# Twelve first tiles of the h projection run contraction-outermost beside the adaLN tiles

## The chip, the cores and the metric

The kernel runs on all 8 NeuronCores of one Trainium2 chip. Every core works through the same program; most of the weights stream through every core, and the last part of the model is divided by tokens (32 of 256 per core). The metric is the device time in microseconds (us) of the slowest core for one execution. The profile is that of core 7 where nothing else is said.

## What is computed

The reference is two transformer blocks over 256 tokens of width 2048. Only the beginning of the first block matters here:

```python
c_act = jax.nn.silu(c)
mod = c_act @ w_ada + b_ada                 # (1, 2048) @ (2048, 6144)
shift, scale, gate = jnp.split(mod, 3, axis=-1)
h = rms_norm(x, norm1_w) * (1.0 + scale) + shift          # 256 x 2048
proj = h @ w_in + b_in
(q, k, v, o, z_a, i_pre, f_pre, u, b_gate, c_gate, z_b, g_a, g_b) = jnp.split(proj, ...)
...
h_b = b_gate * causal_depthwise_conv(c_gate * u, conv_w)
y_b = (h_b * jax.nn.silu(z_b)) @ w_proj_b
```

So every channel of h needs its shift and its scale, and each of them is a product of the one vector `c_act` with 2048 weights. After that come the mLSTM half, the merge, and the second block; the change does not touch their arithmetic.

## The kernel before

**Tiles.** All weights are cut into tiles of 128 output columns by 2048 rows of contraction, 1 MB each in f32, laid out as 16 blocks (KT = 16) of 128 x 128. `tile_list` writes down the order of all tiles by hand, and every engine follows it. SP loads tile n into one of five raw slots as soon as the tile that held the slot is done (L428). ScalarE copies the tile to a rounded type, `w_hi` (L857, `prepare`), with three such buffers; VectorE subtracts to get the remainder `w_lo` in place of the raw tile (L1279). TensorE then computes each block k as three products, hi x hi, hi x lo and lo x hi (L486 to L488, `unit`): the weights are the stationary operand with 128 columns, h the moving one with 256 columns. `tile_done` counts finished tiles and `tile_evac` counts results that were copied out; tile n uses one of four PSUM banks, n % 4.

**The adaLN stage.** The first 32 tiles are shift and scale (`FIRST_ADA`, shift k and scale k in turn). Here the conditioning vector is the stationary operand (`cact_parts`, two columns hi and lo) and the weights are the moving one with 128 columns. Every other tile is "one": rounded and split, 32 products (L493, L492, L495). The others are "plain": unsplit f32, 16 products of two passes each (L483). Each ends as a row of 128 numbers, which ScalarE copies to `rows` (L870), TensorE turns into a column (L522, `fold`), and ScalarE puts into `mod` (L878). Meanwhile ScalarE squares x (L961, during tiles 4 to 7), VectorE sums the squares (L1338), one product adds them over partitions (L559, after tile 11), and VectorE scales x by the reciprocal root (L1341, L1342). `H_PARTS` says after which tiles a quarter of h is made: `scales`, `first_h` (L949, rounds h) and `rest_of_h` (L1311, L1314, the remainder).

**The h tiles.** Then come 16 column blocks j of four tiles, u, c, b and zb, each over all 16 blocks of h. The first tile waits for h by quarters. After block j = 0 come the gate rows, 48 small products (`gate_rows`); at j = 1 `second_rows`, and VectorE's `first_gates`, which works out the mLSTM gates. With each of the first twelve blocks goes one more adaLN tile ("summed": VectorE sums it first, L529 is its one product). VectorE mixes u and c by the convolution and multiplies with b and zb (`branch`).

After this follow the products of the branch, the eight heads of the mLSTM, the merge and the second block.

## Time and profile before

| | |
|---|---|
| median of three timed runs | 2127.03 us (2125.48 to 2129.43) |
| span of the profiled execution, slowest core | 2122.7 us |
| spans of the eight cores | 2111.8 to 2122.7 us |
| TensorE busy, of the span | 86% |
| VectorE, ScalarE busy | 63%, 43% |
| chain of work that ended last, TensorE's share | 76% |
| mean granted TensorE clock of core 7 | 0.930 |
| first product of h tile u of block j = 3 | 212.40 us |

The profile is one execution, and the times are others; the median is 4.3 us above the span, for what lies before the first and behind the last instruction and for the scatter from one execution to the next. The busy times are averages over stages with different limits: the adaLN stage takes the first 130 us or so, the projections of h follow at once.

### The profile page before, as it was taken

How to read it: one execution, taken by the hardware profiler on the slowest of the kernel's cores; microseconds unless marked ns; L12 is line 12 of the kernel's file. 1: busy time of each engine (PE TensorE's matmuls, PEld its weight loads, DVE VectorE, ACT ScalarE, POOL GpSimd, SP SyncE). 2: the span in 40 equal slices, each digit the busy share in tenths (PEclk: the TensorE clock that was granted, in tenths of full speed). 3: DMA queues.
4: the chain of work that ended last, by engine and by line, in shares of the span. 5: the costliest groups of instructions: out<-in, count | busy, mean ns of one | idle time of the engine just before them, and what ended most of it. 6: DMA issues, size and time to landing. Idle time of an engine off the chain costs nothing.

```text
span 2122.7 us, 35556 instructions; the slowest of 8 cores (2111.8 to 2122.7 us)
## 1 busy us (share of the span) xinstructions
PE 1833.7 (86%) x15804; PEld 1777.4 (84%) x15804; DVE 1330.9 (63%) x1339; ACT 915.1 (43%) x1085; POOL 124.7 (6%) x113
## 2 busy tenths in 40 slices
PE   6999999999999999999999999979999878883001
PEld 5789999999999999999999999968898878782000
DVE  3667878855444455555557675676566575846977
ACT  4543433444343455555544344545655573631000
POOL 3000000000000000000000000000000000014820
PEclk9999999999999999999999999999999988886555
DMA  9975666665555445445445666534444365788997
GB/s 307 309 240 188 225 233 221 217 214 182 179 180 184 172 161 168 168 159 168 170 159 191 209 218 235 183 120 132 131 157 158 120 217 181 255 294 295 340 337 250
DMA packets 60457, 436.64 MB, mean 206 GB/s; under 512 B 6896, under 2 KB 7536, under 8 KB 7664
## 3 DMA queue, kind: packets, MB, share of 16 engines
q1 hardware_dynamic: 50208, 364.53, 50.6%
q0 software_dynamic: 9216, 67.11, 9.3%
q10 hardware_dynamic: 880, 2.71, 0.4%
q8 instruction: 125, 2.05, 0.4%
q14 instruction: 28, 0.23, 0.0%
HBM read 434.07 MB, written 0.26 MB: 205 GB/s over the span
## 4 chain that ended last, share of the span: by engine, by line
PE 76%; DVE 8%; DMA 7%; ACT 4%; POOL 3%; issue 2%; SPq 0%; DVEq 0%; POOLq 0%; ACTq 0%
PE bank L486 20%; PE bank L488 20%; PE bank L487 20%; DMA arena<-in_peer_v,arena 5%; PE bank L483 3%; DVE w_lo L1279 3%; POOL arena L1901 2%; PE bank L493 2%; ACT w_hi L857 2%; PE bank L492 2%; DMA arena<-in_w_ada 1%; DMA arena<-in_w_in 1%; PE bank L745 1%; DMA arena<-in_w_query 1%; PE bank L522 1%
## 5 line engine op out<-in xcount | busy, mean ns | idle before, releaser
L1279 DVE TENSOR_TENSOR w_lo<-arena,w_hi 128x2048 fp32r<-128x2048 f32 x304 | 694.2, 2290 | 472.1 <-ACT w_hi L857 468.8
L486 PE MATMUL bank<-h_hi,w_hi 128*128 128x256 f32 x3008 | 865.8, 288 | 20.9 <-DVE w_lo L1279 10.2
L487 PE MATMUL bank<-h_lo,w_hi 128*128 128x256 f32 x3008 | 854.5, 284 | 0.0
L488 PE MATMUL bank<-h_hi,w_lo 128*128 128x256 f32 x3008 | 854.4, 284 | 0.0
L486 PEld LDWEIGHTS bank<-h_hi,w_hi 128*128 128x128 f32 x3008 | 580.7, 193 | 27.6 <-issue 17.8
L857 ACT ACTIVATE w_hi<-arena 128x2048 fp32r<-128x2048 f32 x304 | 579.5, 1906 | 31.5 <-DMA arena<-in_w_ada 18.8
L487 PEld LDWEIGHTS bank<-h_lo,w_hi 128*128 128x128 f32 x3008 | 580.9, 193 | 0.3
L488 PEld LDWEIGHTS bank<-h_hi,w_lo 128*128 128x128 f32 x3008 | 580.3, 193 | 0.0
L866 ACT ACTIVATE arena<-bank,par 128x256 f32<-128x256 f32 x144 | 68.5, 475 | 396.1 <-PE bank L488 395.8
L833 PE MATMUL bank<-arena,same_token 128*32 128x512 f32 x8 | 6.1, 927 | 174.7 <-DVE arena L1812 174.7
L833 PEld LDWEIGHTS bank<-arena,same_token 128*32 128x32 f32 x8 | 1.2, 157 | 179.2 <-issue 177.8
L486 PE MATMUL bank<-branch_hi,w_hi 128*128 128x256 f32 x512 | 144.9, 283 | 0.0
L487 PE MATMUL bank<-branch_lo,w_hi 128*128 128x256 f32 x512 | 144.9, 283 | 0.0
L488 PE MATMUL bank<-branch_hi,w_lo 128*128 128x256 f32 x512 | 144.9, 283 | 0.0
L493 PE MATMUL bank<-w_hi,own_parts 128*72 128x128 f32 (+1 forms) x832 | 122.2, 237 | 13.9 <-DVE own_parts L1289 7.9
L493 PEld LDWEIGHTS bank<-w_hi,own_parts 128*72 128x72 f32 (+1 forms) x832 | 112.1, 149 | 17.5 <-DVE own_parts L1289 8.8
L492 PE MATMUL bank<-w_lo,own_parts 128*36 128x128 f32 (+1 forms) x780 | 111.2, 234 | 0.0
L1875 POOL TENSOR_TENSOR arena<-arena,masks 128x256 f32<-128x256 f32 x16 | 11.6, 734 | 1685.2 <-ACT arena L1031 1062.1
L486 PEld LDWEIGHTS bank<-branch_hi,w_hi 128*128 128x128 f32 x512 | 98.3, 192 | 0.0
L487 PEld LDWEIGHTS bank<-branch_lo,w_hi 128*128 128x128 f32 x512 | 98.3, 192 | 0.0
L488 PEld LDWEIGHTS bank<-branch_hi,w_lo 128*128 128x128 f32 x512 | 98.3, 192 | 0.0
L492 PEld LDWEIGHTS bank<-w_lo,own_parts 128*36 128x36 f32 (+1 forms) x780 | 92.5, 119 | 0.2
(366 smaller groups left out, 2245.0 us busy)
## 6 DMA issues: line engine op xcount, KB each, us to landing
arena<-in_w_in SPq DMA_DIRECT2D x216, 1024.0 KB, 5.1
arena<-in_w_ada SPq DMA_DIRECT2D x48, 1024.0 KB, 8.1
arena<-in_w_out SPq DMA_DIRECT2D x32, 1024.0 KB, 6.3
arena<-in_w_pb SPq DMA_DIRECT2D x16, 1024.0 KB, 5.0
arena<-in_w_pa SPq DMA_DIRECT2D x16, 1024.0 KB, 5.9
arena<-in_w_query SPq DMA_DIRECT2D x16, 1024.0 KB, 16.4
arena<-in_x ACTq DMA_DIRECT2D x1, 2048.0 KB, 17.2
arena<-in_x SPq DMA_DIRECT2D x1, 2048.0 KB, 13.7
```

The lines of the kernel that those rows point to most:

```text
L483: ins = mm(bank[0:m, 0:P], operand[:, k, :], raw[s][:, k, :], start=first, stop=last)
L486: mm(bank[:, 0:T], wh, hi[:, k, :], start=first, stop=False)
L487: mm(bank[:, 0:T], wh, lo[:, k, :], start=False, stop=False)
L488: ins = mm(bank[:, 0:T], wl, hi[:, k, :], start=False, stop=last)
L492: mm(bank[0:m // 2, 0:P], operand[:, k, 0:m // 2], wl, start=False, stop=False)
L493: ins = mm(bank[0:m, 0:P], operand[:, k, :], wh, start=first, stop=last)
L522: ins = mm(bank[:, T:T + by.shape[1]], src[0:by.shape[0], 0:P], by, start=True, stop=True)
L745: ins = mm(banks[4][:, q * P:(q + 1) * P], dC[:, q, :], dD[:, q, :], start=True, stop=True)
L857: fn(w_hi[m % HI][:, :, :], raw[SLOT[m]], ACT.Copy).then_inc(rounded, 1)
L866: fn(dst, ended(tag, i)[:, 0:T], func, **kw).then_inc(tile_evac, 1)
L1279: v.tensor_tensor(w_lo[s][:, :, :], raw[s], w_hi[m % HI][:, :, :].bitcast(F32), ALU.subtract).then_inc(split, 1)
L1901: nc.gpsimd.indirect_dma_start(gathered[b], None, table, bass.IndirectOffsetOnAxis(ap=idx[:, i:i + 1], axis=0)).then_inc(g_landed[b], 16)
```

## The change

- The shift and scale tiles are now all of one kind, "column": rounded and split, with the weights as the stationary operand and `cact_parts` (2 columns) as the moving one (`column_tile`), so that the result is a column at once. Rows and folds are gone from this stage; VectorE adds the hi and lo columns and the bias straight from PSUM (`scale_and_shift`). Scale k comes before shift k.
- h is made block by block, 16 times, as soon as scale k and shift k are known (`round_h`, `split_h`).
- The twelve tiles u, b, c, zb of j = 0, 1, 2 leave the list of tiles. They are loaded in eight steps of two contraction blocks (`load_wave`, three transfers per step, 1.5 MB together, in pieces of 1 KB), rounded and split with 3072 columns at a time, and multiplied contraction-outermost (`wave`): step k adds block k of h to all twelve results, which lie in banks 0 to 5. After step 15 ScalarE copies them out (`WAVE_EVACS`).
- The sum of squares of x is now taken on TensorE, 16 products ahead of all else.
- The h tiles of the list start at j = 3 (`WAVE`). The gate rows move from j = 0 to j = 3, `first_gates` and `second_rows` from j = 1 to j = 4, and the summed adaLN tiles from j = 0..11 to j = 4..15.
- `BANK` replaces n % 4. Some semaphores are merged.

```diff
-FIRST_ADA = [i for k in range(KT) for i in (k, KT + k)]
+FIRST_ADA = [i for k in range(KT) for i in (KT + k, k)]
+WAVE = 3
+WAVE_TILES = 4 * WAVE
+WAVE_K = 2
+WAVE_STEPS = KT // WAVE_K
+WAVE_EVACS = [4 * j + t for j in range(WAVE) for t in range(3)] + [4 * j + 3 for j in range(WAVE)]
...
-    for n, i in enumerate(FIRST_ADA):
-        add("ada", i, "ada", i, "plain" if n % 2 else "one")
-    for j in range(KT):
+    for i in FIRST_ADA:
+        add("ada", i, "ada", i, "column")
+    for j in range(WAVE, KT):
         for tag in ("u", "c", "b", "zb"):
             add(tag, j, "in", IN1[tag] + j, "full")
-        if j < KT - LATE_ADA:
-            add("ada", 32 + j, "ada", 32 + j, "summed")
+        if j > WAVE:
+            add("ada", 28 + j, "ada", 28 + j, "summed")
...
+BANK = [6 + n // 2 % 2 if n < FIRST else (7, 6)[n - FIRST] if n < FIRST + 2 else n % BANKS for n in range(NT)]
...
+            def load_wave(step):
+                if step >= 2:
+                    sp.wait_ge(wave_done, step - 1)
+                tiles = a["w_in"][IN1["u"]:IN1["ga"]].rearrange("(t j) p k c -> p t j k c", j=KT)
+                for j in range(WAVE):
+                    sp.dma_start(wave_raw[step % 2][:, 4 * j:4 * j + 4, :].rearrange("p t (k c) -> p t k c", c=P),
+                                 tiles[:, :, j, WAVE_K * step:WAVE_K * (step + 1), :]).then_inc(wave_landed[step % 2], 16)
             for n in range(NT):
+                if n < FIRST and n % 4 == 2:
+                    load_wave(n // 4)
...
+            def column_tile(n):
+                s, f = SLOT[n], n % HI
+                pe.wait_ge(split, SPLIT_NO[n] + 1)
+                o = bank_of(n)[:, 2 * n:2 * n + 2]
+                for k in range(KT):
+                    mm(o, w_hi[f][:, k, :], cact_parts[:, k, :], start=k == 0, stop=False)
+                    ins = mm(o, w_lo[s][:, k, :], cact_parts[:, k, :], start=False, stop=k == KT - 1)
+                ins.then_inc(tile_done, 1)
+            def wave(k):
+                step, at = divmod(k, WAVE_K)
+                cols = slice(at * P, (at + 1) * P)
+                pe.wait_ge(h_split, k + 1)
+                pe.wait_ge(wave_split, step + 1)
+                for w in range(WAVE_TILES):
+                    o = banks[w // 2][:, w % 2 * T:(w % 2 + 1) * T]
+                    wh, wl = wave_hi[step % 2][:, w, cols], wave_lo[step % 2][:, w, cols]
+                    mm(o, wh, h_hi[:, k, :], start=k == 0 and w % 2 == 0, stop=False, skip_group_check=True)
+                    mm(o, wh, h_lo[:, k, :], start=False, stop=False, skip_group_check=True)
+                    ins = mm(o, wl, h_hi[:, k, :], start=False, stop=k == KT - 1, skip_group_check=True)
...
+            for k in range(KT):
+                if k % 4 == 0:
+                    pe.wait_ge(squares, k // 4 + 1)
+                ins = mm(banks[5][:, 0:T], ones[:, :], x_squares[:, k, :], start=k == 0, stop=k == KT - 1)
+            ins.then_inc(ss_ready, 1)
             pe.wait_ge(cond_split, 1)
-            for t, i in enumerate(FIRST_ADA):
-                tile("ada", i, cact[:, :].unsqueeze(2) if PLAIN[NO["ada", i]] else cact_parts)
...
+            for k in range(KT):
+                for n in (2 * k, 2 * k + 1):
+                    column_tile(n)
+                if k:
+                    wave(k - 1)
+            wave(KT - 1)
```

On ScalarE and VectorE each step k now holds the roundings and splits of two tiles, `scale_and_shift`, `round_h` and `split_h` for block k - 1, and in every other step the rounding and split of a wave block.

How the instructions stand on **TensorE** in the adaLN stage of before, where a split tile ends, an unsplit one follows and the next split one begins (`rows` holds the row to be turned; a word in brackets names what the instruction waits for):

```order
L493 MATMUL bank<-w_hi_59,cact_parts 2x128
L522 MATMUL bank<-ones,rows 128x1 [waits rows_ready]
L483 MATMUL bank<-arena,cact 1x128 [waits slot0_landed,tile_evac]
L483 MATMUL bank<-arena,cact 1x128 x15
L522 MATMUL bank<-ones,rows 128x1 [waits rows_ready]
L493 MATMUL bank<-w_hi_58,cact_parts 2x128 [waits split,tile_evac]
```

And after, at the same engine where two adaLN tiles end and the first wave step begins:

```order
L598 MATMUL bank<-cact_parts,w_hi_58 128x2
L599 MATMUL bank<-cact_parts,w_lo_52 128x2
L611 MATMUL bank<-h_hi,wave_hi_71 128x256 [waits wave_split,h_split]
L612 MATMUL bank<-h_lo,wave_hi_71 128x256
L613 MATMUL bank<-h_hi,wave_lo_69 128x256
```

The results are 128 x 2 where they were 2 x 128: the weights have moved to the stationary side. Between each two adaLN tiles and the next two there now stand the 36 products of a wave step.

The beginning of **ScalarE**'s program before (L857 rounds a tile, L870 and L878 take a row and a column of adaLN):

```order
L857 ACTIVATE w_hi_58<-arena 128x2048 [waits slot0_landed]
L857 ACTIVATE w_hi_60<-arena 128x2048 [waits slot2_landed]
L870 ACTIVATE rows<-bank 2x128 [waits tile_done]
L878 ACTIVATE mod<-bank,par 128x1 [waits folded]
L870 ACTIVATE rows<-bank 1x128 [waits tile_done]
L857 ACTIVATE w_hi_59<-arena 128x2048 [waits tile_done,slot4_landed]
```

And after (L1015 rounds a tile, L1022 a wave block, L1028 a block of h; L1037 squares x, L1041 is the root):

```order
L1015 ACTIVATE w_hi_58<-arena 128x2048 [waits slot0_landed]
L1037 ACTIVATE arena<-arena 128x1024 [waits x_in]
L1037 ACTIVATE arena<-arena 128x1024 x3
L1015 ACTIVATE w_hi_59<-arena 128x2048 [waits slot1_landed]
L1041 ACT_TABLE_LOAD
L1041 ACTIVATE arena<-bank,eps_col 128x256 [waits ss_ready]
L1022 ACTIVATE wave_hi_71<-arena 128x3072 [waits wave0_landed]
L1015 ACTIVATE w_hi_60<-arena 128x2048 [waits slot2_landed]
```

The squares of x and the root have moved from the stage's middle to its beginning, ahead of the rounding of the third tile.

## Rows read from the trace of the kernel before

**Rows 1.** First line of the page: the whole execution

```profile
span 2122.7 us, 35556 instructions; the slowest of 8 cores (2111.8 to 2122.7 us)
```

**Rows 2.** Busy us by stretch: length, PE, PEld, DVE, ACT, POOL; granted clock, DMA share, GB/s

```profile
100.00:120.00 20.00, 19.97 (x218) 16.22 (x217) 10.03 (x10) 10.18 (x22) 0.00 (x0) 1.00 0.99 317
```

**Rows 3.** Timeline of TensorE (start us, us, what) around the start of tile u3

```profile
198.82 0.36 PE L486 MATMUL bank<-h_hi,w_hi 128*128 128x256 f32 x1 [2.99 <-DVE w_lo L1279]
212.40 0.36 PE L486 MATMUL bank<-h_hi,w_hi 128*128 128x256 f32 x1
212.60 0.28 PE L487 MATMUL bank<-h_lo,w_hi 128*128 128x256 f32 x1
212.72 0.28 PE L488 MATMUL bank<-h_hi,w_lo 128*128 128x256 f32 x1
```

**Rows 4.** Timeline of TensorE: one split adaLN tile and one unsplit tile

```profile
41.27 0.22 PE L493 MATMUL bank<-w_hi,cact_parts 128*2 128x128 f32 x1
43.13 0.22 PE L493 MATMUL bank<-w_hi,cact_parts 128*2 128x128 f32 x1
43.59 3.65 PE L483 MATMUL bank<-arena,cact 128*1 128x128 f32 x32
```

**Rows 5.** Timeline of TensorE on core 0: 128-column loads, 32 columns streamed

```profile
1792.90 0.38 PE L680 MATMUL bank<-arena 128*128 128x32 f32 x2 [1.78 <-DVE arena L1615]
1794.46 0.39 PE L681 MATMUL bank<-arena 128*128 128x32 f32 x2
1796.70 0.61 PE L680 MATMUL bank<-arena 128*128 128x32 f32 x2
1798.40 0.61 PE L680 MATMUL bank<-arena 128*128 128x32 f32 x2
```

**Rows 6.** Groups by form, weight loads: count, busy us, mean ns

```profile
L487 PEld LDWEIGHTS bank<-h_lo,w_hi 128*128 128x128 f32 x3008 | 580.9, 193 | 0.3
L667 PEld LDWEIGHTS bank<-arena 128*128 128x128 f32 x16 | 2.4, 190 | 0.2
L493 PEld LDWEIGHTS bank<-w_hi,cact_parts 128*2 128x2 f32 x256 | 23.2, 91 | 20.0 <-issue 16.1 <-DVE w_lo L1279 1.9 <-ACT mod L878 1.8
```

**Rows 7.** Timeline of TensorE, core 7: h products at the low clock

```profile
1449.39 0.41 PE L486 MATMUL bank<-h_hi,w_hi 128*128 128x256 f32 x1
1450.03 0.41 PE L486 MATMUL bank<-h_hi,w_hi 128*128 128x256 f32 x1
```

**Rows 8.** DMA queues in 0 to 60 us (packets, MB, share); x (KB, us to landing)

```profile
q1 hardware_dynamic: 2155, 15.77, 79.4%
q10 hardware_dynamic: 880, 2.71, 14.9%
arena<-in_x ACTq DMA_DIRECT2D x1, 2048.0 KB, 17.2
```

**Rows 9.** Groups by form, 0 to 140 us: count, busy us, mean ns, idle before

```profile
L1279 DVE TENSOR_TENSOR w_lo<-arena,w_hi 128x2048 fp32r<-128x2048 f32 x19 | 43.6, 2295 | 55.1 <-ACT w_hi L857 55.0
L857 ACT ACTIVATE w_hi<-arena 128x2048 fp32r<-128x2048 f32 x20 | 38.1, 1903 | 21.3 <-DMA arena<-in_w_ada 18.8 <-DMA arena<-in_w_in 2.5
L949 ACT ACTIVATE h_hi<-arena,mod,w1s 128x256 fp32r<-128x256 f32 x16 | 8.3, 588 | 1.4 <-DVE w1s L1300 1.4
L964 ACT ACT_TABLE_LOAD x1 | 1.3, 1283 | 0.0
L1341 DVE RECIPROCAL arena<-arena 128x256 f32<-128x256 f32 x1 | 1.7, 1746 | 0.0
L1342 DVE TENSOR_TENSOR arena<-arena 128x4096 f32<-128x4096 f32 x1 | 4.4, 4425 | 0.0
```

**Rows 10.** Busy time by stretch on core 0, PEclk the granted clock

```profile
1794.00:1796.00 2.00, 2.00 (x17) 2.00 (x17) 0.85 (x2) 0.00 (x0) 0.00 (x0) 0.82 0.86 328
1798.00:1800.00 2.00, 2.00 (x10) 2.00 (x11) 0.00 (x0) 0.38 (x1) 0.00 (x0) 0.50 0.00 0
```

**Rows 11.** Busy time by stretch on core 7

```profile
1451.00:1453.00 2.00, 2.00 (x15) 2.00 (x15) 1.11 (x3) 1.12 (x1) 0.82 (x2) 0.75 0.00 0
```

More of the change, by code:

```diff
@@ L135 @@
 SUMMED = [kind == "summed" for *_, kind in TILES]
-FOLDED = [kind not in ("full", "summed") for *_, kind in TILES]
+FOLDED = [kind not in ("full", "summed", "column") for *_, kind in TILES]
 FOLD_NO = [sum(FOLDED[:n]) for n in range(NT + 1)]
@@ L141 @@
 RAW, HI, BANKS = 5, 3, 4
+FIRST = len(FIRST_ADA)
+BANK = [6 + n // 2 % 2 if n < FIRST else (7, 6)[n - FIRST] if n < FIRST + 2 else n % BANKS for n in range(NT)]
+BANK_BEFORE = [max((m for m in range(FIRST, n) if BANK[m] == BANK[n]), default=None) for n in range(NT)]
 EXTRA = 4
@@ L396, in build, with bank_of, evacuated @@
         N_PARAMS = 5
+        def bank_of(n):
+            return banks[BANK[n]]
+        def evacuated(engine, n):
+            engine.wait_ge(tile_evac, n - FIRST + 1)
         def b3(ap, n):
@@ L459, in weights_of @@
             def weights_of(n):
-                if n >= BANKS:
-                    pe.wait_ge(tile_evac, n - BANKS + 1)
+                if n >= FIRST:
+                    if BANK_BEFORE[n] is not None:
+                        evacuated(pe, BANK_BEFORE[n])
+                    elif BANK[n] < WAVE_TILES // 2:
+                        pe.wait_ge(wave_evac, 1 + max(WAVE_EVACS.index(2 * BANK[n] + m) for m in range(2)))
                 if PLAIN[n]:
@@ L470, in unit @@
                 s, f = SLOT[n], n % HI
-                bank = banks[n % BANKS]
+                bank = bank_of(n)
                 if k == 0 and not early(n - 1):
@@ L510, in fold @@
                 pe.wait_ge(rows_ready, FOLD_NO[n] + 1)
-                src, bank = rows[:, FOLD_NO[n] % 2, :], banks[n % BANKS]
+                src, bank = rows[:, FOLD_NO[n] % 2, :], bank_of(n)
                 if kind == "turned":
@@ L515, in fold @@
                 else:
-                    if tag == "ada":
-                        by = ones[0:1 if kind == "plain" else 2, 0:1]
-                    elif kind == "plain":
+                    if kind == "plain":
                         by = ident[0:OWN, 0:OWN]
@@ L563, in _ @@
+            wave(KT - 1)
             h = (h_hi, h_lo)
-            for j in range(KT):
+            for j in range(WAVE, KT):
                 for tag in ("u", "c", "b", "zb"):
-                    tile(tag, j, h, ahead=(h_split, 4) if j == 0 and tag == "u" else None)
-                    if j == 1 and tag == "u":
+                    tile(tag, j, h)
+                    if j == WAVE + 1 and tag == "u":
                         second_rows(1)
-                if j < KT - LATE_ADA:
-                    summed_tile(NO["ada", 32 + j])
-                if j == 0:
+                if j > WAVE:
+                    summed_tile(NO["ada", 28 + j])
+                if j == WAVE:
@@ L1317, in _, with split_tile @@
[L1317 to L1323 removed]
+            v.tensor_scalar(scale_bias[:, :], cols("bada", 2 * KT)[:, KT:2 * KT], 1.0, None, ALU.add)
+            def split_tile(n):
+                split_to[0] = n + 1
+                dve.wait_ge(rounded, ROUND_NO[n] + 1)
+                v.tensor_tensor(w_lo[SLOT[n]][:, :, :], raw[SLOT[n]], w_hi[n % HI][:, :, :].bitcast(F32),
+                                ALU.subtract).then_inc(split, 1)
@@ new lines, in _ @@
+            for k in range(KT):
+                split_tile(2 * k)
+                if k:
+                    scale_and_shift(k - 1)
+                split_tile(2 * k + 1)
+                if k == 0:
+                    dve.wait_ge(rms_ready, 1)
+                    link(v.reciprocal(start_rms, start_rms))
+                    for q in range(4):
+                        part = slice(4 * q, 4 * q + 4)
+                        v.tensor_tensor(x_first[:, part, :], x_first[:, part, :], b3(start_rms, 4),
+                                        ALU.mult).then_inc(xr_ready, 1)
+                if k:
+                    split_h(k - 1)
+                if k == 2:
```

252 lines of the change are left out of this document (140 added, 112 removed).

## Prediction

> **What bounds the kernel now.** I read the spans first [rows 1], then the busy time by stretch, because the change touches only the program's first tenth. In 100 to 120 us [rows 2] the 16 DMA engines are busy 0.99 of the time at 317 GB/s and TensorE 19.97 of 20 us, while ScalarE and VectorE are half idle. So the adaLN stage runs at the rate at which 1 MB tiles arrive, and TensorE has been given just enough work to fill it. Behind that stage TensorE alone sets the pace: products of the h tiles follow each other every 0.12 us (212.60 to 212.72) without a gap [rows 3]. The thought of the change is to give the first stage work of the second. What decides is therefore whether TensorE has time to spare there, and in the changed kernel that hangs on what one adaLN tile costs it.
>
> The mark for the comparison is the first product of tile u3, at 212.40 us [rows 3]. From there on both kernels do the same, except that the changed one has three things still ahead of it: the gate rows (48 products, 48 x 0.12 = 5.8 us), the wait of 2.99 us that stands at 198.82 [rows 3], and three summed tiles of two passes each (3 x 2 x 0.111 = 0.7). To break even it has to reach u3 at 212.4 - 5.8 - 3.0 - 0.7 = 202.9 us. Whatever it is later than that, the whole program is later, as TensorE works on without slack. The execution shown has a span of 2122.7 us [rows 1]; the median of the timed runs, 2127.03, is 4.3 us more, for what lies around the span, and I add the difference to the median.
>
> **The adaLN tiles (the dearest edit).** Until now the weights stream through TensorE as the moving operand: 32 products of a tile that is split take 1.86 us for 31 steps (41.27 to 43.13), 0.060 each, and a tile that is not split takes 3.65 us [rows 4]. The change turns this around. Each product now loads 128 columns of weights as the stationary operand and streams two columns past them, 32 products a tile, 1024 in all. The bare streaming is next to nothing, so a product costs its weight load. The nearest rows are 128-column loads with only 32 columns behind them: at the high clock 14 passes take 1.56 us (1792.90 to 1794.46), 0.111 each; at the low clock 8 passes take 1.70 us (1796.70 to 1798.40), 0.2125 each [rows 5]. Those operands are plain f32 and these are rounded ones, but the recorded load is the same, 193 and 190 ns, and a load of two columns is 91 [rows 6]. I take 0.111 and 0.2125 as the ends; the far lower bound is 0.060, if the load hid entirely.
>
> **The wave.** 16 steps of 12 x 3 = 36 products with 256 columns, 576 in all. They are the products that the twelve tiles cost anyway, 0.12 each at the high clock [rows 3] and (1450.03 - 1449.39) / 3 = 0.213 at the low one [rows 7].
>
> **The start.** The sum of squares moves ahead of every adaLN tile, so the first h now waits for x. It lands 17.2 us after an issue in the first 2 us [rows 8], at about 18.6. ScalarE squares it in 4 pieces of half a tile, about 0.95 us each by its 1.90 for a tile [rows 9]; TensorE sums 16 blocks from 19.6 on, two passes each of 256 columns, at twice 3.65 / 32 = 0.114 us [rows 4], so 7.3 us at the high clock and 14.6 at the low one, ending between 27 and 34; I take 30. The table load (1.28) and the root (as L949, 0.59) follow, the reciprocal 1.75, the product with x 4.4, the split of the first wave block (one and a half tiles, 3.4) and that of adaLN tile 2 (2.3) [rows 9]: 43.8 us. Until then TensorE can do tiles 0 and 1 and no more, because the rounding of tile 2 is queued on ScalarE behind the wait for that sum, and its split on VectorE behind the one for the root. With the ends of the sum and some slack on either side this is 40 to 50 us.
>
> **The sum.** From 43.8 us on stand 30 tiles, 960 products, and 576 of the wave. At the high clock (2.4 GHz, a granted clock of 1.0) 960 x 0.111 + 576 x 0.12 = 175.7, u3 at 219.5, 16.6 us later than the mark: 2143.6 us. At the low clock (1.2 GHz, 0.5) 960 x 0.2125 + 576 x 0.213 = 326.7, u3 at 370.5, 167.6 later: 2294.6 us. So the clock decides more than all else.
>
> **Which clock.** On core 0 the granted clock falls in 1794 to 1796 (0.82 on average) and is 0.50 in 1798 to 1800, although TensorE and its weight loads are busy 2.00 of 2.00 us in both [rows 10]; the work there is the 128-column loads with 32 columns behind them, and some with 128 [rows 5]. In the changed kernel two adaLN tiles in a row are 64 such loads with two columns behind them, 7 us or more with the array nearly empty, and then 36 dense products, under which the clock came back from 0.50 elsewhere (0.75 on average in 1451 to 1453, in the dense h products that begin ahead of it) [rows 7, 11]. I read from this that loads do not hold the clock up, that it falls in each pair of adaLN tiles and rises in each wave step, and I take half of either kind at either level: 960 x 0.162 + 576 x 0.1665 = 251.4. u3 starts at 295.2, 92.3 us later: 2127.0 + 92.3 = **2219.3 us**, my forecast.
>
> The Trainium skill (TensorE: Matmul & The Clock Gate, section "Why this matters for your kernels") has it that a TensorE kept busy without a break gets and keeps the full clock. The rows above disagree for this kind of work; by the rule the time would be that of the first rival.
>
> **What I cost at nothing, and its cover.** Per step of h ScalarE has two roundings (3.8), one block of h (0.6) and half a wave rounding (1.4), 5.8 us; VectorE two splits (4.6), half a wave split (1.7) and about 1 us of h, 7.3 [rows 9]. TensorE needs 64 x 0.111 + 36 x 0.12 = 11.4 us even at the high clock, and h of step k is made while it does the next two tiles. If that cover went, each step would add the block of h and its split, some 2 us, 16 times. The transfers: the SP queue took 79.4% of 16 x 60 us for 15.77 MB, 48.3 us per MB; the ScalarE queue took 143 us, of which x takes 101 at that rate, so its 0.61 MB in small packets cost 69 us per MB [rows 8]. The 24 wave transfers move 12.6 MB in pieces of 1 KB: with 33.6 MB of adaLN tiles that is (33.6 x 48.3 + 12.6 x 69 + 143) / 16 = 164 us for the stage, 9.7 per step, below 11.4. They are issued by SP in the row of tile loads and wait for an earlier wave; the tile load behind them is needed more than a step later. The twelve evacuations on ScalarE run beside tiles u3 and c3, which use banks 6 and 7 and do not wait for them. The merged semaphores and the tail of the program cost nothing.
>
> **Rivals.** First, the clock holds: 2143.6 us, from 2140 with a start at 40. For it speaks that the wave is dense; against it [rows 10]. Second, the weight load hides or streams faster for rounded operands: at 0.060 a product the engine would be done at 43.8 + 57.6 + 69.1 = 170.5, and the transfers would set the end: 166 us, and about 14 more for rounding, split, h and two wave steps of the last tile, u3 at 180 and 23 us earlier, 2104 us. It decides below (202.9 - 43.8 - 69.1) / 960 = 0.094 us a product. Against it speak the equal loads in [rows 6]. The Trainium skill (the same page, section "Weight-path perf modes — Fast Weight Load (FWL) and DoubleRow") says that a faster load is on for 128 weights of a type other than FP32; if the rounded type counted as such, this rival would hold, and the 193 ns here speak against it. Third, the clock stays low almost throughout: 2294.6 us.
>
> **How the numbers follow.** Forecast 0.65, the clock holds 0.18, the load is cheap 0.09, the clock always low 0.08. The forecast's own range goes from a quarter of the products at the low level (175.7 + 37.8 = 213.5 of work, 2181 us) to three quarters of them (289.0 of work, 2257 us, and 2263 with a start at 50). The range of 8 in 10 takes in the first rival as well, from 2139 to 2263. Faster by over 0.2% (about what a measurement of this kernel can tell from no change) needs the second rival: 0.09. Within 0.2% lies only the best edge of the first: 0.03. Slower: 0.88.
>
> **What would show it.** In the changed profile the adaLN products should follow each other every 0.11 us or more, and twice that in stretches where the granted clock is 0.5; the slices up to 300 us should show the clock well under 1.0 with TensorE busy, and DMA well under its present share. u3 should start near 295. A spacing near 0.06, or DMA busy at 0.99 up to the end of the stage, would prove me wrong towards faster; a granted clock of 1.00 throughout would give the first rival; and a TensorE idle for long after 45 us would mean that the chain which makes h, and not TensorE, sets the pace.

## The result, and the profile after

The changed kernel takes 2223.47 us (median of three executions, 2222.59 to 2232.21) beside 2128.23 us for the kernel before in the same runs: a ratio of 1.0456, 95% interval 1.0433 to 1.0479. Executions in which the cores of one die ran at a lower clock than the others and took longer, such as one of this kernel with 2263.34 us, are left out of every time and ratio below, and a kernel of which only two executions were left has no ratio. A ratio is estimated together with its interval and differs a little from the quotient of two medians. The profiled execution of the changed kernel took 2222.59 us. The forecast was 2219.3 us. The views below are of the slowest core of each run, which is core 1 for the changed kernel.

The page of the changed kernel (first line; then busy tenths of TensorE, the granted clock and the share of the DMA engines in 40 slices of 55.5 us):

```profile
span 2220.9 us, 35522 instructions; the slowest of 8 cores (2201.1 to 2220.9 us)
...
PE   4999999999999999999999999988999878884000
...
PEclk7667699999999999999999999988999989787555
DMA  8556635666655554444444666643444346688997
```

The span grew by 98 us over [rows 1], and it is all at the front: in the second to fifth slice TensorE is busy nine tenths or more, its clock is granted at six or seven tenths, and the DMA engines stand at five or six tenths where they were at 0.99 [rows 2]. Busy time by stretch says the same in numbers (length; busy us of PE, PEld, DVE, ACT, POOL; granted clock, DMA share, GB/s). A granted clock between 0.50 (1.2 GHz) and 1.00 (2.4 GHz) is an average over time at either level:

```profile
60.00:80.00 20.00, 20.00 (x123) 20.00 (x123) 12.39 (x17) 8.88 (x5) 0.00 (x0) 0.67 0.48 170
100.00:120.00 20.00, 20.00 (x110) 20.00 (x109) 10.79 (x10) 8.72 (x6) 0.00 (x0) 0.59 0.71 243
120.00:140.00 20.00, 20.00 (x142) 20.00 (x141) 6.56 (x10) 2.77 (x3) 0.00 (x0) 0.78 0.64 152
300.00:320.00 20.00, 20.00 (x169) 20.00 (x169) 14.58 (x27) 9.45 (x11) 0.00 (x0) 1.00 0.39 124
```

TensorE is the bound of the stage now. In these rows it has no idle moment, and it gets 110 to 142 products done in 20 us where the h products behind the stage make 169. Stretches of one us show the pattern of the clock inside one step (two column tiles until 83.3, a wave step until 89.6, then the next pair):

```profile
80.00:81.00 1.00, 1.00 (x6) 1.00 (x6) 0.14 (x1) 0.00 (x0) 0.00 (x0) 0.50 0.92 328
...
87.00:88.00 1.00, 1.00 (x8) 1.00 (x7) 1.00 (x2) 0.00 (x0) 0.00 (x0) 0.63 0.00 0
...
89.00:90.00 1.00, 1.00 (x12) 1.00 (x10) 0.29 (x1) 0.00 (x0) 0.00 (x0) 1.00 0.00 0
...
93.00:94.00 1.00, 1.00 (x11) 1.00 (x11) 0.00 (x0) 0.65 (x1) 0.00 (x0) 1.00 0.95 87
94.00:95.00 1.00, 1.00 (x10) 1.00 (x9) 0.00 (x0) 1.00 (x1) 0.00 (x0) 0.79 0.93 93
```

In this step the clock comes back while the wave's 256-column products run, is still at 1.00 some four us into the column tiles that follow, and falls among them. The timeline of TensorE has the two marks of the prediction, the first product of adaLN tile 2 and the first of u3 (L527), and between them the two spacings of column products:

```profile
54.10 0.37 PE L598 MATMUL bank<-cact_parts,w_hi 128*128 128x2 f32 x1 [12.22 <-DVE w_lo L1391]
...
80.06 0.35 PE L599 MATMUL bank<-cact_parts,w_lo 128*128 128x2 f32 x1
80.27 0.35 PE L598 MATMUL bank<-cact_parts,w_hi 128*128 128x2 f32 x1
...
89.99 0.25 PE L598 MATMUL bank<-cact_parts,w_hi 128*128 128x2 f32 x1
90.10 0.25 PE L599 MATMUL bank<-cact_parts,w_lo 128*128 128x2 f32 x1
...
299.46 0.28 PE L527 MATMUL bank<-h_hi,w_hi 128*128 128x256 f32 x1
```

A column product takes 0.21 us at 0.50 and 0.11 at 1.0. u3 starts at 299.5, 96.6 us behind the break-even of 202.9; the profiled time is 95.6 us above 2127.03. Nothing is given back or lost later. Tile 2 starts at 54.1, after a wait of 12.2 us. The timeline of ScalarE shows what was late:

```profile
45.70 2.76 ACT L1022 ACTIVATE wave_hi<-arena 128x3072 fp32r<-128x3072 f32 x1 [14.44 <-DMA arena<-in_w_in]
49.69 1.91 ACT L1015 ACTIVATE w_hi<-arena 128x2048 fp32r<-128x2048 f32 x1 [1.23 <-DMA arena<-in_w_ada]
```

ScalarE stood 14.4 us at the rounding of the wave's first block, and the rounding of tile 2 is the row behind it. In all it waited seven times for a block up to u3 (groups of waits: us in total, times, longest), but only that first wait reached TensorE:

```profile
PE bank L623 <- ACT arena L1037: 21.0, 1, 21.0
PE bank L598 <- DVE w_lo L1391: 12.2, 1, 12.2
...
ACT wave_hi L1022 <- DMA arena<-in_w_in: 57.6, 7, 14.4
```

### The profile page after: what moved, and what is told of

Its sections match the earlier page's. It is cut to its first block, busy times and chain, and to the rows that moved or that the text cites. A ratio compares the mean times of both kernels' runs of the same rounds, so it can differ in the third digit from the quotient of the medians.

```text
span 2220.9 us, 35522 instructions; the slowest of 8 cores (2201.1 to 2220.9 us)
## 1 busy us (share of the span) xinstructions
PE 1925.1 (87%) x15770; PEld 1887.6 (85%) x15770; DVE 1368.9 (62%) x1410; ACT 932.6 (42%) x1033; POOL 121.3 (5%) x113
## 4 chain that ended last, share of the span: by engine, by line
PE 78%; DMA 7%; DVE 7%; ACT 3%; POOL 3%; issue 2%; SPq 0%; DVEq 0%; POOLq 0%; ACTq 0%
PE bank L527 19%; PE bank L529 18%; PE bank L528 18%; DMA arena<-in_peer_v,arena 4%; PE bank L599 3%; PE bank L598 3%; POOL arena L2024 2%; DMA arena<-in_w_in 2%; DVE w_lo L1368 2%; PE bank L611 2%; PE bank L612 1%; PE bank L613 1%; PE bank L524 1%; PE bank L534 1%; ACT w_hi L928 1%
## 5 line engine op out<-in xcount | busy, mean ns | idle before, releaser
L1368 DVE TENSOR_TENSOR w_lo<-arena,w_hi 128x2048 fp32r<-128x2048 f32 x276 | 629.9, 2290 | 397.6 <-ACT w_hi L928 396.0
L527 PE MATMUL bank<-h_hi,w_hi 128*128 128x256 f32 x2816 | 810.4, 288 | 18.2 <-DVE w_lo L1368 10.3
L529 PE MATMUL bank<-h_hi,w_lo 128*128 128x256 f32 x2816 | 799.7, 284 | 0.0
L528 PE MATMUL bank<-h_lo,w_hi 128*128 128x256 f32 x2816 | 799.7, 284 | 0.0
L527 PEld LDWEIGHTS bank<-h_hi,w_hi 128*128 128x128 f32 x2816 | 543.3, 193 | 25.4 <-issue 18.6
L528 PEld LDWEIGHTS bank<-h_lo,w_hi 128*128 128x128 f32 x2816 | 543.3, 193 | 0.3
L928 ACT ACTIVATE w_hi<-arena 128x2048 fp32r<-128x2048 f32 x276 | 525.7, 1906 | 10.3 <-DMA arena<-in_w_in 3.1
L598 PE MATMUL bank<-cact_parts,w_hi 128*128 128x2 f32 x512 | 141.5, 291 | 12.2 <-DVE w_lo L1391 12.2
L527 PE MATMUL bank<-branch_hi,w_hi 128*128 128x256 f32 x512 | 144.9, 283 | 0.0
L599 PE MATMUL bank<-cact_parts,w_lo 128*128 128x2 f32 x512 | 143.7, 295 | 0.0
L598 PEld LDWEIGHTS bank<-cact_parts,w_hi 128*128 128x128 f32 x512 | 128.7, 251 | 12.3 <-DVE w_lo L1391 12.3
L599 PEld LDWEIGHTS bank<-cact_parts,w_lo 128*128 128x128 f32 x512 | 129.9, 254 | 0.0
## 6 DMA issues: line engine op xcount, KB each, us to landing
arena<-in_w_in SPq DMA_DIRECT2D x24, 512.0 KB, 13.1
```

Source lines behind the costliest of these rows:

```text
L527: mm(bank[:, 0:T], wh, hi[:, k, :], start=first, stop=False)
L528: mm(bank[:, 0:T], wh, lo[:, k, :], start=False, stop=False)
L529: ins = mm(bank[:, 0:T], wl, hi[:, k, :], start=False, stop=last)
L598: mm(o, w_hi[f][:, k, :], cact_parts[:, k, :], start=k == 0, stop=False)
L599: ins = mm(o, w_lo[s][:, k, :], cact_parts[:, k, :], start=False, stop=k == KT - 1)
L928: fn(w_hi[m % HI][:, :, :], raw[SLOT[m]], ACT.Copy).then_inc(rounded, 1)
```

## The experiments

The theory is the prediction's: a column tile is a row of 128-column loads with almost nothing (2 columns) behind them, which at full clock costs nearly twice what the moving form costs, and under which the clock falls besides. The rivals that were tested are that any load, or the alternation, pulls the clock down; that the wave is the loss and not the tiles; and that transfers set the end anyway.

**256 columns behind each load.** The two columns are repeated so that there are 256 to stream; all else is as in the changed kernel.

```diff
-                o = bank_of(n)[:, 2 * n:2 * n + 2]
+                o = bank_of(n)[:, n % 2 * T:n % 2 * T + 256]
...
-                    mm(o, w_hi[f][:, k, :], cact_parts[:, k, :], start=k == 0, stop=False)
+                    c = cact_parts[:, k:k + 128, :].rearrange("p a b -> p (a b)")
+                    mm(o, w_hi[f][:, k, :], c, start=k == 0, stop=False)
...
```

> The changed kernel, but each product of a column tile streams 256 columns behind its load of 128 instead of 2. Only the two columns of the scale or the shift are used; the other 254 are sums that nobody reads, so the arithmetic is larger and nothing else changes. Theory (what streams behind a load decides the clock): the granted clock stays at 1.0 through the stage, a column product takes .12 us as a product of the wave does, although it has 128 times the columns; the 960 products from tile 2 on take 115 us and the wave's 576 take 69, so the first product of u3 starts at 54 + 115 + 69 = 238 us instead of 299.5 and the time falls by 61 us to about 2166. Rival (the loads, or the share of time that the engine is occupied, decide the clock, and 2 columns are as good as 256): the clock stays near .7, the time stays at 2228 or above, since a product of 256 columns at the low level takes .213 as well.

Measured: 2181.43 us, ratio 1.0255 [1.0194, 1.0317] (the interval of a ratio stands in brackets from here on); 2174.82 us in the profiled execution, u3 at 254.2. Stretches (columns as above) and TensorE's timeline and waits:

```profile
60.00:80.00 20.00, 20.00 (x169) 20.00 (x168) 17.58 (x23) 9.39 (x6) 0.00 (x0) 1.00 0.51 169
200.00:220.00 20.00, 12.39 (x90) 12.19 (x89) 11.27 (x9) 10.79 (x6) 0.00 (x0) 0.83 0.77 209
```

```profile
67.89 0.28 PE L600 MATMUL bank<-cact_parts,w_lo 128*128 128x256 f32 x1
68.01 0.28 PE L599 MATMUL bank<-cact_parts,w_hi 128*128 128x256 f32 x1
```

```profile
PE bank L599 <- DVE w_lo L1395: 27.5, 6, 14.7
```

128 times the streamed work makes the kernel faster. The loads, their number and the order are the same; the clock is 1.00 where TensorE does not wait, 169 products fit into 20 us, and a column product takes 0.12. So the loads do not bring the clock down by themselves: the same loads go with a clock that falls to 0.50 when 2 columns stream behind each, and with 1.00 when 256 do. Of the 61 us expected 45 came. Of the waits, 27.5 us in all, 14.7 are the start (tile 2 came at 51.3) and 12.8 are five later ones that the changed kernel does not have; where the longest of these stands, from 200 to 220 us, the clock was at 0.83 on average. These waits and the clock around them are the rest. The next two runs say what is waited for.

**The wave's first block later.**

```diff
-                if n < FIRST and n % 4 == 2:
-                    load_wave(n // 4)
+                if n == 5 or 2 < n < FIRST and n % 4 == 2:
+                    load_wave(n // 4 if n > 5 else 0)
...
-                if k % 2 == 0:
+                if k == 1 or k and k % 2 == 0:
                     round_wave(k // 2)
```

> The changed kernel, but the first block of the wave is loaded behind tile 4 instead of between tiles 1 and 2, and rounded one step later, behind h's first block. Theory (ScalarE waited 14.4 us for that block with tile 2's rounding queued behind it, and TensorE waited 12.2 us for tile 2): tile 2's first product moves from 54.1 to about 44 us, all that follows moves with it, and the time falls by about 10 us to 2218. Rival (the transfers, not their order, set when tile 2 is there, or the wave's first block is then late for its own products): tile 2 or the first product of the wave waits as long, the time stays within 3 us of 2228.

Measured: 2208.58 us, ratio 1.0372 [1.0295, 1.0449]; profiled 2211.24, u3 at 288.9, 10.6 earlier. TensorE's waits up to 330 us are down to one row:

```profile
PE bank L623 <- ACT arena L1037: 19.8, 1, 19.8
```

The wait for tile 2, which now starts at 40.7, is gone, and all that follows has moved with it: 10.6 us at u3, 11.4 in the profiled time. The start stall was the block's place in two queues (SyncE's loads and ScalarE's roundings), not the amount to be moved.

**Both at once.** The two edits above together.

> Both separate repairs of the changed kernel at once: 256 columns behind each load of a column tile (254 of the sums are not used), and the first block of the wave behind tile 4. Theory (the start stall and the clock are two independent terms): tile 2 starts at about 44 us instead of 59, the clock stays at 1.0, u3 starts at 240 to 245 instead of 254.3 and the time is about 2168; it is still slower than the kernel before by 40 us, which is the column form at full clock. Rival (with the clock held, transfers bind, so an earlier start only makes the next block late): u3 stays at 250 or later, the time at 2178 or more.

Measured: 2176.11 us, ratio 1.0235 [1.0210, 1.0260]; profiled 2176.11, u3 at 258.3.

```profile
PE bank L599 <- DVE w_lo L1395: 22.8, 5, 7.3
...
PE bank L612 <- DVE wave_lo L1402: 5.9, 1, 5.9
...
ACT wave_hi L1023 <- DMA arena<-in_w_in: 62.1, 8, 13.9
```

The rival held for u3 (250 or later); the time is 2 us below the 2178 that it named. Tile 2 started at 39.3, which is 12 us earlier than with 256 columns alone (51.3 there, and not the 59 that the expectation has), but these came back as waits further on: 5.9 us ahead of the first wave step and up to 7.3 ahead of later tiles, behind a ScalarE that stood 62 us for wave blocks. With the clock at 1.00 away from the waits, the blocks of the wave are the next bound, and the change still loses 2.3%.

**No wave.** The 32 column tiles alone, then all 16 column blocks (the code for the wave is taken out, `WAVE = 0`).

> The changed kernel without the wave: the 32 column tiles alone, then all 16 column blocks of u, c, b, zb as in the kernel before. It separates the two halves of the change. Theory (2 columns behind each load let the clock fall, and the wave is what raises it in between): without the wave the clock stays at .50 through all 32 column tiles, 960 products x .213 = 205 us from tile 2 at 44, then u0 to the end of zb2 12 x 48 x .12 = 69 us: u3 at 318 us and the time near 2128 + 115 = 2243, more than with the wave. Rival (the alternation between tiles and wave, or the wave's transfers, upset the clock and the order): the products run at .111, 107 us, u3 at 220 and the time near 2145.

Measured: 2248.24 us, ratio 1.0533 [1.0453, 1.0612]; profiled 2272.26, which is 24 us above the median of the four.

```profile
40.00:60.00 20.00, 20.00 (x95) 20.00 (x96) 11.08 (x19) 6.71 (x5) 0.00 (x0) 0.50 0.46 157
220.00:240.00 20.00, 20.00 (x95) 20.00 (x95) 7.71 (x10) 3.92 (x3) 0.00 (x0) 0.50 0.44 156
260.00:280.00 20.00, 20.00 (x171) 19.44 (x170) 10.53 (x12) 8.31 (x8) 0.00 (x0) 1.00 0.55 188
```

The kernel before starts the same product, the first of u0, here:

```profile
129.02 0.39 PE L486 MATMUL bank<-h_hi,w_hi 128*128 128x256 f32 x1
```

Column tiles alone run at 0.50 in the stretches shown, on all eight cores, and with half of the DMA engines' time unused. u0 starts at 251.2 (44 + 205 = 249 was expected), 122 us behind the kernel before, and the time is 119 us behind it. From 260 to 280 us, under h products, the clock is at 1.00. So in the changed kernel it was the wave under which the clock rose; without it the loss is larger by all executions, 2239.92 us and more beside 2232.21 and less, although the intervals of the two ratios overlap.

**The wave's products among the column products.** The same products as in the run with the late block, one by one in between.

```diff
-                for n in (2 * k, 2 * k + 1):
-                    column_tile(n)
-                if k:
-                    wave(k - 1)
...
+                for at, pair in enumerate(pairs):
+                    next(pair)
+                    for _ in range(9 * (at + 1) // 8 - 9 * at // 8):
+                        next(products, None)
```

> The changed kernel with the first block late (2210 us, u3 at 288.9) and the same products, but the wave's products stand one by one among those of the column tiles (nine behind every sixteen), with h's block two steps back instead of one. The number of loads and of streamed columns is unchanged; only the pattern is. In the changed kernel the clock falls inside each pair of column tiles and rises inside each wave. Theory A (the level follows the run of short products, so no run, no fall): the clock holds at 1.0, 960 x .111 + 576 x .12 = 176 us, u3 at 220 to 230, the time near 2146. Theory B (the mean work behind the loads decides, and it is too little): .50 throughout the mixed part, (960 + 576) x .213 = 327 us, u3 at 350 to 375 and the time near 2280. Between the two, at 2200 to 2220, the pattern would be indifferent.

Measured: 2322.47 us, ratio 1.0928 [1.0882, 1.0974]; profiled 2328.28, u3 at 410.6.

```profile
80.00:100.00 20.00, 20.00 (x95) 20.00 (x95) 4.49 (x6) 2.51 (x2) 0.00 (x0) 0.50 0.04 8
380.00:400.00 20.00, 20.00 (x96) 20.00 (x96) 2.62 (x3) 0.30 (x1) 0.00 (x0) 0.50 0.18 61
```

```profile
PE bank L598 <- DVE w_lo L1400: 44.9, 6, 13.0
...
ACT wave_hi L1031 <- DMA arena<-in_w_in: 125.5, 8, 25.2
```

```profile
90.70 0.21 PE L598 MATMUL bank<-cact_parts,w_hi 128*128 128x2 f32 x1
90.77 0.35 PE L599 MATMUL bank<-cact_parts,w_lo 128*128 128x2 f32 x1
90.98 0.56 PE L613 MATMUL bank<-h_hi,wave_hi 128*128 128x256 f32 x1
```

The same 1600 products go with a clock of 0.50 in the whole of the mixed part when they are mixed, and of about 0.7 on average when they stand in blocks. Theory B held for the clock. Its 2280 us lacked another 45 us that TensorE of the slowest core, shown here, waits for tiles, while ScalarE waits 125 for blocks, which in this order are used up a step later. On core 0, which waits 4.7 us for tiles, u3 starts at 367.7, between the 350 and 375 of that theory. So the amount of work over the stage does not fix the clock. What the changed kernel has above 0.50, it owes to the wave's products standing together.

**The adaLN tiles turned back, the wave kept.** The tiles get the form that half of them had before (kind "one": two columns loaded, 128 columns of weights streaming, rows, a fold).

```diff
-        add("ada", i, "ada", i, "column")
+        add("ada", i, "ada", i, "one")
...
                 if k:
+                    take_rows("ada", k - 1, 2)
+                    take_folded(2 * k - 2)
+                    take_folded(2 * k - 1)
                     round_h(k - 1)
```

> The changed kernel with its wave and its order, but the 32 adaLN tiles turned back: the two columns of the conditioning are loaded, the 128 columns of weights stream behind them, and the result comes as two rows that a fold turns into a column (as every second tile of the kernel before does). Theory (the column form is the loss, the wave is not): a tile takes 32 x .060 = 1.9 us in place of 3.6 to 6.8, the clock holds, the stage's PE work is 32 x 1.9 + 576 x .12 = 131 us, and the transfers (51.4 MB that took 59.8% of 300 us, 179 us) bind instead; u3 starts at 190 to 205 us and the time is 2115 to 2130, level with the kernel before. Rival (the wave with its short transfers and its place between tiles is the loss): u3 stays at 280 or later, the time at 2205 or more.

Measured: 2199.3 us (profiled) and 2187.6, u3 at 277.0. This lies between the two sides, 3 us short of the 280 that the rival named for u3, and 72 us behind the theory. Stretches and waits:

```profile
60.00:80.00 20.00, 19.75 (x224) 18.88 (x221) 15.84 (x19) 12.16 (x15) 0.00 (x0) 1.00 0.67 202
80.00:100.00 20.00, 8.24 (x99) 7.87 (x97) 6.20 (x6) 6.67 (x8) 0.00 (x0) 0.84 0.84 249
```

```profile
PE bank L563 <- ACT rows L937: 86.1, 9, 15.6
...
ACT wave_hi L1020 <- DMA arena<-in_w_in: 79.4, 8, 12.8
```

Where TensorE has work it makes 224 products in 20 us at a clock of 1.00, beside 123 in the same stretch of the changed kernel. But every second step it then stands: its folds wait for rows that ScalarE copies, and ScalarE stands at the rounding of a wave block. The column form is a loss on TensorE, as the theory has it, and taking it away uncovers another one that was hidden behind it: the wave does not get its blocks in time.

**Rounding the blocks one step later.** The run before, with the first block late and each block rounded a step later.

> The run with the adaLN tiles turned back gained only 15 to 20 us, since TensorE waited 86 us in nine places for the rows that ScalarE copies, and ScalarE stood 79 us at the rounding of the wave's blocks, ahead of those copies, for a block that is only asked for when the block two before it is used up. This kernel is that run with the wave's blocks rounded one step later (behind the next step's rows and h) and the first block loaded behind tile 4. Theory (the stall is ScalarE's order, and behind it lies the loop of a two-buffer wave: 12 us to land, 2.8 to round, 3.4 to split, against 20 us of products between its use): the waits fall below 30 us, a pair of steps takes 20 to 22 us in place of 27, u3 starts at 225 to 235 us in place of 277 and the time is about 2150. Rival (the column form is the whole loss, so a form whose products are short should bring the stage below the kernel before): u3 at 190 to 205, time 2130 or less. Second rival (the blocks' landing time is the whole bound and the order is indifferent): u3 within 10 us of 277, time 2195 or more.

Measured: 2199.73 us (profiled) and 2191.32, u3 at 276.2: the second rival's side for u3 and on either side of its 2195 in time, but not for its reason, since the wait moved. The last row is SyncE's (SPq): how long it stood at the load of a block for the block's buffer.

```profile
PE bank L563 <- ACT rows L937: 74.3, 8, 16.2
...
ACT w_hi L1013 <- DMA arena<-in_w_ada: 80.4, 14, 18.0
...
SPq L463 <- PE bank L607: 99.5, 6, 21.7
```

**The blocks on GpSimd's queue.** The run before, with the blocks asked for by GpSimd.

```diff
-                    sp.dma_start(wave_raw[step % 2][:, 4 * j:4 * j + 4, :]...
+                    nc.gpsimd.dma_start(wave_raw[step % 2][:, 4 * j:4 * j + 4, :]...
```

> The run with turned adaLN tiles and late rounding did not lose the stall, it moved it: ScalarE now stands 80 us for adaLN tiles (14 times), and u3 stayed at 276. SyncE asks for the wave's blocks and the adaLN tiles in one order, so a block that waits for its buffer holds back the adaLN tiles behind it. Here the wave's blocks are asked for by GpSimd, which is idle from 18 us on, and SyncE's queue holds adaLN tiles alone; nothing else differs. Theory (the one queue is the stall): ScalarE's wait for adaLN tiles falls below 25 us, u3 starts at 230 to 245 and the time is about 2160. Rival (the loop of a two-buffer wave, from a block's last product to its successor's landing, rounding and split, is the bound, on whichever queue): TensorE then waits for the wave's split instead, u3 stays at 260 or later, the time at 2190 or more.

Measured: 2175.47 us (profiled) and 2168.42, u3 at 258.9. Waits, and the DMA queue that carried the blocks (packets, MB, share of 16 engines up to 260 us):

```profile
PE bank L552 <- ACT rows L926: 59.6, 8, 19.1
...
ACT w_hi L1002 <- DMA arena<-in_w_ada: 52.3, 7, 12.6
...
q0 software_dynamic: 3456, 12.58, 31.4%
```

Between the two sides. In the run before, SyncE stood 99.5 us at blocks that waited for a buffer, with adaLN tiles behind them; here its queue holds none, and u3 comes 17 us earlier. The edit changed more than the queue, though: the same 12.58 MB now go in 3456 packets, where SyncE's queue had 12,672 more packets (18,000 in place of 5328). So that the 17 us are the common queue's alone is likely but not shown. With a queue of their own the tiles still keep ScalarE waiting 52 us, in half as many places, and TensorE hardly waits for the wave's split (3.6 us), against the rival. What of the rest is the round of two buffers and what is tiles and blocks landing at once, these three runs do not tell apart; it stays open.

**A wave of two column blocks in three buffers.** The turned tiles and late rounding, `WAVE = 2`, a block asked for three blocks ahead.

> A candidate: the turned-back adaLN tiles with late rounding, and a wave of two column blocks (8 tiles) in three buffers instead of three blocks in two, so that a block is asked for three blocks ahead. The first tile behind the stage is then u2. In the kernel before u3 starts at 202.9 (break-even), u2 four tiles of 5.8 us earlier, at about 180. Work here: 32 tiles x 1.9 + 384 products x .12 = 107 us behind tile 2 at 44 to 50 us, transfers (33.6 + 8.4 MB) some 145 us from 12 us on. Theory (only the buffer loop held the turned form back): u2 starts at 160 to 180 us and the time is 2110 to 2130. Rival (the fold's round trip through ScalarE in each step holds it, whatever the buffers): waits of 30 us and more on the rows remain, u2 at 195 or later, the time 2143 or more.

Measured: 2155.08 us, ratio 1.0127 [1.0108, 1.0147]; profiled 2156.28, u2 at 211.7 where 180 is break-even.

```profile
100.00:120.00 20.00, 16.76 (x185) 15.94 (x183) 12.45 (x12) 11.87 (x15) 0.00 (x0) 0.91 0.92 258
160.00:180.00 20.00, 14.97 (x160) 14.45 (x158) 11.23 (x11) 10.51 (x12) 0.00 (x0) 0.83 0.88 248
```

The rival held, with 36.6 us of waits for rows. But the DMA engines are busy again, 0.88 to 0.92, and at that move 248 to 258 GB/s, where the kernel before moves 317 at 0.99 [rows 2]. That fits the price of the blocks worked out below; a wave of two column blocks in larger pieces was not tried.

**Four tiles, whole and resident.** u, b, c, zb of the first column block are loaded whole behind tile 4 and used as f32 against h; the adaLN tiles are turned back.

```diff
+                for t, tag in enumerate(WAVE_TAGS):
+                    sp.dma_start(wave_raw[t], a["w_in"][IN1[tag]]).then_inc(wave_landed, 16)
...
+                    ins = mm(o, wave_raw[w][:, k, :], x_first[:, k, :], start=k == 0 and w % 2 == 0, stop=k == KT - 1,
```

> A candidate that takes from the change what the runs left standing: products of w_in with a block of h as soon as the block is known, but of only four tiles (u, b, c, zb of the first column block), each loaded once and whole (1 MB, as every tile of the kernel before) behind tile 4, used as unrounded f32 against h itself (no rounding, no second part), between adaLN tiles in the form with moving weights; u1 runs ahead of the last wave step. A tile that the wave takes costs the transfers of the stage 3.1 us and saves 5.8 us of products behind it. Break-even: u3 starts at 202.9 in the kernel before, u1 8 tiles of 5.8 us earlier, at 156. Theory (the loss of the change is the column form and the late, small blocks, not work beside the transfers): 36 tiles at 3.1 us behind a start at about 18 us are there at 130 to 135, u1 starts at 142 to 150, the time is 2113 to 2121. Rival (a step's round trip through ScalarE, the fold and VectorE, not the transfers, sets the pace, 7 us a step): u1 at 156 to 165, the time 2127 to 2140.

Measured: 2119.31 us, ratio 0.9982 [0.9955, 1.0009]; profiled 2117.38, u1 at 148.4.

```profile
80.00:100.00 20.00, 18.83 (x214) 16.37 (x211) 15.29 (x14) 14.71 (x21) 0.00 (x0) 1.00 0.92 301
```

u1 came where it was expected, the clock holds, and with whole tiles the transfers run at 301 GB/s at the same share of 0.92 that moved 258 in small blocks. The interval includes 1: it is level with the kernel before, and a gain of a quarter per cent is not shown.

**Its folds among the wave's products.** Both folds of a step are put off, and one goes ahead of every second product of the wave.

> The candidate with four resident tiles (2117.4 us in its profiled execution; u1 at 148.5, where 142 to 150 was expected) with one change: the folds of both adaLN tiles of a step stand among the wave's four products, not one of them straight behind the second tile. In the candidate TensorE stood 9.2 us in 14 places in front of a fold, for rows that ScalarE was still to copy. Theory (these waits pace the stage, since TensorE is busy 18 to 19.5 us of each 20): they fall below 3 us, u1 starts at 141 to 145 us and the time is 2110 to 2116. Rival (the transfers pace it, with a share of .87 to .93, and TensorE waits elsewhere instead): u1 at 146 or later, the time within 3 us of 2119.

Measured: 2122.58 us, ratio 0.9990 [0.9962, 1.0018]; profiled 2119.9, u1 at 150.0. The theory failed: u1 is no earlier, and the waits did not fall. u1 and the profiled time are the rival's, the median is 0.6 us outside its bounds:

```profile
PE bank L559 <- ACT rows L934: 9.0, 14, 2.4
```

No version beats the kernel before by more than its interval.

| Kernel | First product behind the stage | Profiled execution, us | Ratio to before |
|---|---|---|---|
| changed | u3 299.5 | 2222.59 | 1.0456 [1.0433, 1.0479] |
| 256 columns | u3 254.2 | 2174.82 | 1.0255 [1.0194, 1.0317] |
| first block late | u3 288.9 | 2211.24 | 1.0372 [1.0295, 1.0449] |
| both | u3 258.3 | 2176.11 | 1.0235 [1.0210, 1.0260] |
| no wave | u0 251.2 | 2272.26 | 1.0533 [1.0453, 1.0612] |
| products mixed | u3 410.6 | 2328.28 | 1.0928 [1.0882, 1.0974] |
| tiles turned back | u3 277.0 | 2199.3 | none |
| and blocks rounded later | u3 276.2 | 2199.73 | none |
| and blocks on GpSimd's queue | u3 258.9 | 2175.47 | none |
| two column blocks, three buffers | u2 211.7 | 2156.28 | 1.0127 [1.0108, 1.0147] |
| four resident tiles | u1 148.4 | 2117.38 | 0.9982 [0.9955, 1.0009] |
| and both folds put off | u1 150.0 | 2119.9 | 0.9990 [0.9962, 1.0018] |

## Why the prediction was right, point by point

**The mark and the tail: right.** u3 96.6 us behind break-even and 95.6 us in time. The runs agree: u3 moved by 10.6 (late block) and 45.3 us (256 columns), and the profiled time by 11.4 and 47.8.

**A column product: right.** 0.111 and 0.2125 were taken from f32 loads with 32 columns behind them [rows 5]; the rows of after have 0.11 and 0.21. Here rounded operands load no faster than f32, so the second rival (below 0.094) is out. The Trainium skill (TensorE: Matmul & The Clock Gate, section "Weight-path perf modes — Fast Weight Load (FWL) and DoubleRow") excepts FP32 from its faster load. These rows show no faster load for the rounded type; whether that is because it counts as FP32, no run here shows.

**Half of the products at either level: right, and why is shown.** 245.4 us passed from tile 2 (54.1) to u3 (299.5), beside 251.4. Solved for the share f at the low level, 175.7 + f x (960 x 0.1015 + 576 x 0.093) = 245.4 gives 0.46. Counted by the spacing in TensorE's timeline, 0.42 of the column products and 0.51 of the wave's ran at the low level, since the clock rises late in a wave step and falls late in a pair of tiles, as in the step shown above. The half itself was a middle between two ends more than a reading, so its closeness is luck: the same products in blocks give 0.46, mixed they give 1, and with 256 columns behind the loads 0 where TensorE does not wait. What was argued, that the clock falls under loads with 2 columns behind them and rises under the wave, stands on three runs (256 columns, no wave, mixed).

**The start: the step that failed.** "The start" summed to 43.8 us with 40 to 50 as its ends, and tile 2 came at 54.1. The sum takes the split of the first wave block at its 3.4 us as if the block had landed; it had not. The rounding of that block began at 45.70, after 14.4 us of waiting, and tile 2's rounding stood behind it. The terms ahead of it held: the sum of squares was done at 30.7 (30 was taken), and x was scaled at 37.7 (38). The run with the block behind tile 4 shows that this is the whole of the miss: no wait for tile 2, u3 10.6 us earlier. More than half of the 10.3 us (54.1 less 43.8) was balanced by the 6 us that the work term was too large, so it is luck that 2219.3 came out nearer than its parts.

**What was costed at nothing: right for this kernel, wrong for its rivals.** "Below 11.4" a step of 9.7 us was to be hidden, and in the changed kernel TensorE never waited after tile 2. (The 9.7 leaves out the 143 us of the ScalarE queue; with them the sum is 164.7 us, or 10.3 per step, still below 11.4.) But the price was too low: the SP queue took 0.598 x 16 x 300 = 2870 us up to 300 us,

```profile
q1 hardware_dynamic: 18000, 51.38, 59.8%
...
arena<-in_w_in SPq DMA_DIRECT2D x24, 512.0 KB, 13.1
```

and less 38.8 MB of whole tiles at 48.3 that leaves 996 us for 12.6 MB of blocks, 79 us per MB where 69 was taken. That is an estimate and no fixed price: the same subtraction gives 73 for the turned tiles (63.0% of 16 x 277 us for 51.38 MB) and 95 for the wave of two column blocks (79.5% of 16 x 210 us for 47.19 MB, 8.39 of them blocks). More than that, the amount was weighed and not the round trip: a block is asked for when the one two before it is used up, and takes 13.1 us to land. Where TensorE was made faster (256 columns, turned tiles) this came out as waits of 13 to 86 us. So the first rival was not 2143.6: with the clock held the kernel took 2176 to 2181 us. The second rival's 2104 was not had with this wave even where a product was as short as it assumed (turned tiles, 2168 to 2200 us).

**The rivals.** The first rests on the rule that a busy TensorE keeps its clock. The Trainium skill (TensorE: Matmul & The Clock Gate, section "Why this matters for your kernels") advises to keep TensorE busy without gaps for the full clock. The row of 100 to 120 us, busy 20.00 of 20.00 at 0.59, contradicts the rule for this work, and so does the run without the wave, 0.50 for some 200 us of unbroken work. The third, low almost throughout at 2294.6, is what the mixed order does (2322).

## What to carry to other kernels

Before turning a product around, price its weight load, not its streaming: here 2 columns and 256 behind a load of 128 cost 0.11 and 0.12 us at full clock, and with the 2 the clock fell besides. Work moved into a stage that the transfers bind brings its bytes along, so its gain is the product's time less the transfer's at best (here 5.8 us for 48 products of 0.12 less, at 48.3 us per MB over 16 engines, 3.2 us a tile), and waits for buffers or in a shared queue can turn that around. When a repair uncovers a second wait, look at which engine stands in front of which queue before blaming the bandwidth.

## What was unexpected of the hardware

The order of the same products decided the clock: in blocks of 36 and 64 the granted clock swings between 0.50 and 1.00 and TensorE makes 110 to 142 products in 20 us; one by one in between, it stays at 0.50 and makes 95 or 96. And adding columns to a product made it faster: 0.12 us with 256 columns, where 2 columns took 0.21 for four in ten of the products.
